# Uneven parts for the 528-token matmuls: 280 and 248 columns, side by side across two PSUM banks

**Profiler page.** The page is one execution under the profiler, slowest core; times in us unless marked ns, Lnnn a source line. Parts: engine busy times, 40 slices in busy tenths (PEclk is TensorE's granted clock), DMA queues, the critical chain, the costliest instruction groups (busy, mean ns, idle before and its releaser), DMA issues.

```text
span 1541.3 us, 29779 instructions
## 1 busy us (share of the span) xinstructions
PE 1526.5 (99%) x12343; PEld 1368.3 (89%) x12343; DVE 1045.9 (68%) x1750; ACT 577.6 (37%) x1038; POOL 360.1 (23%) x333
## 2 busy tenths in 40 slices
PE   9999999999999999999999999998999999999998
PEld 9999999999998899899898898887888988888887
DVE  6656565775867678676887678777615787787346
ACT  5323222353354244434445455472112256541121
POOL 0000000020422124032342124334430043343510
PEclk9999999999999999999999999999999999999999
DMA  5322322323333334323334143554234334562331
GB/s 171 110 83 84 104 88 83 110 82 103 98 115 91 103 102 119 111 84 101 94 112 148 60 136 96 164 159 128 84 108 137 98 114 148 148 169 82 121 125 55
DMA packets 151859, 170.75 MB, mean 111 GB/s; under 512 B 6348, under 2 KB 122480, under 8 KB 151728
## 3 DMA queue, kind: packets, MB, share of 16 engines
q1 hardware_dynamic: 119728, 138.71, 29.4%
q10 hardware_dynamic: 31920, 29.97, 6.6%
q0 software_dynamic: 80, 0.20, 0.0%
HBM read 151.82 MB, written 17.04 MB: 110 GB/s over the span
## 4 chain that ended last, share of the span: by engine, by line
PE 48%; DMA 2%; DVE 1%; issue 0%; ACTq 0%; ACT 0%
PE acc L415 13%; PE acc L417 13%; PE acc L416 13%; PE aux L417 1%; PE aux L416 1%; PE aux L415 1%; PE aux L1420 1%; DMA p_turn<-sqs 1%; DMA pt_second<-p_turn 1%; PE aux L1463 1%; DMA p_turn<-xns 1%; PE aux L1438 1%; PE aux L1439 0%; PE aux L1386 0%; PE aux L643 0%; PE aux L645 0%
## 5 line engine op out<-in xcount | busy, mean ns | idle before, releaser
L415 PE MATMUL acc<-xhis,whi 128*128 128x264 f32 (+2 forms) x1848 | 609.0, 330 | 0.0
L417 PE MATMUL acc<-xhis,wlo 128*128 128x264 f32 (+2 forms) x1848 | 601.9, 326 | 0.0
L416 PE MATMUL acc<-xlos,whi 128*128 128x264 f32 (+2 forms) x1848 | 601.8, 326 | 0.0
L415 PEld LDWEIGHTS acc<-xhis,whi 128*128 128x128 f32 x1848 | 348.1, 188 | 29.5 <-issue 0.6
L417 PEld LDWEIGHTS acc<-xhis,wlo 128*128 128x128 f32 x1848 | 347.9, 188 | 29.2
L416 PEld LDWEIGHTS acc<-xlos,whi 128*128 128x128 f32 x1848 | 348.2, 188 | 27.1
L410 POOL TENSOR_TENSOR wlo<-raw,whi 128x1024 fp32r<-128x1024 f32 x84 | 206.7, 2462 | 371.9 <-DVE whi L2612 371.9
L406 ACT ACTIVATE whi<-raw 128x1024 fp32r<-128x1024 f32 x158 | 164.0, 1048 | 131.5 <-PE acc L417 119.3
L410 DVE TENSOR_TENSOR wlo<-raw,whi 128x1024 fp32r<-128x1024 f32 x81 | 99.8, 1235 | 36.9 <-ACT whi L406 36.7
L2290 DVE TENSOR_TENSOR wlo<-raw,whi 128x1024 fp32r<-128x1024 f32 x77 | 95.0, 1236 | 27.3 <-ACT whi L406 27.1
L2612 DVE CAST whi<-raw 128x1024 fp32r<-128x1024 f32 x84 | 61.4, 733 | 54.0 <-PE acc L417 53.8
(11 more groups left out here) (394 smaller groups left out, 2781.1 us busy)
## 6 DMA issues: line engine op xcount, KB each, us to landing
raw<-in_w_in SPq DMA_DIRECT2D x38, 1024.0 KB, 5.6
raw<-in_hgrn_w_in SPq DMA_DIRECT2D x32, 1024.0 KB, 5.9
raw<-in_pool_w_in SPq DMA_DIRECT2D x15, 1024.0 KB, 5.6
raw<-in_pool_w_out SPq DMA_DIRECT2D x8, 1024.0 KB, 5.0
raw<-in_hgrn_w_out SPq DMA_DIRECT2D x8, 1024.0 KB, 5.1
raw<-in_w_out SPq DMA_DIRECT2D x8, 1024.0 KB, 5.0
v_turn<-vb ACTq DMA_DIRECT2D x8, 544.0 KB, 2.7
raw<-in_pool_w_grp SPq DMA_DIRECT2D x4, 1024.0 KB, 5.1
```

The source lines that it names most:

```text
L415: pe.matmul(dst, stat[0], mov[0], start=first, stop=False)
L416: pe.matmul(dst, stat[0], mov[1], start=False, stop=False)
L417: return pe.matmul(dst, stat[1], mov[0], start=False, stop=last)
```

**Starting point.**

- time, median of 3: 1539.3 us (1537.59 to 1543.49)
- span of the profiled execution: 1541.3 us
- TensorE busy (matmul): 1526.5 us, 99%
- TensorE busy (weight load, overlapped): 1368.3 us, 89%
- VectorE busy: 1045.9 us, 68%
- ScalarE busy: 577.6 us, 37%
- granted TensorE clock: 0.9 of full speed or more in all 40 slices

**Task.**

```
h = concatenate([meta, x], axis=1)               # 16 + 512 tokens
hn = rmsnorm(h, norm_w[0]); v, gate = split(hn @ pool_w_in, 2)
u = (trailing mean of v over 2, 4, 8, 16 tokens) - v
h = h + ((einsum(u, w_grp) * scale) * silu(gate)) @ pool_w_out
hn = rmsnorm(h, norm_w[1]); q, f, i, g = split(hn @ hgrn_w_in, 4)
h = h + (gated linear recurrence of q, f, i) * silu(g) @ hgrn_w_out
```

**Patch.** The parts become 280 and 248 columns. The first lies in the last 280 places of the first bank, the second in the first 248 of the next, so that the 528 sums stand in one contiguous row. VectorE reads that row as one run instead of two halves.

```diff
-TH = T // 2
+TA, TB = 280, 248
+SPLIT = [(0, TA), (TA, TB)]
...
+        def all_of(buf):
+            return buf[:, :, :].rearrange("p b t -> p (b t)")[:, 512 - TA:512 + TB]
+        def part_of(buf, n):
+            return buf[:, 0, 512 - TA:512] if n == 0 else buf[:, 1, 0:TB]
...
-            parts = [(0, 0 if rhs is of_xc else META, SEQ)] if tokens == SEQ else [(0, 0, TH), (1, TH, TH)]
+            parts = [(0, 0 if rhs is of_xc else META, SEQ)] if tokens == SEQ else [(n, t0, w) for n, (t0, w) in enumerate(SPLIT)]
...
-                    mm = products(pe, acc[slot][:, bank, 0:w], (hi[:, k, cols], lo[:, k, cols]),
+                    dst = acc[slot][:, 0, 0:SEQ] if tokens == SEQ else part_of(acc[slot], bank)
+                    mm = products(pe, dst, (hi[:, k, cols], lo[:, k, cols]),
                                   rhs(k, t0, w), k == 0, k == K - 1)
...
         def acc_all(slot):
-            return acc[slot][:, :, 0:TH]
+            return all_of(acc[slot])
...
-                        dve.tensor_tensor(halves(ga[:, n, :]), acc_all(slot), halves(rstd[:, :]),
+                        dve.tensor_tensor(ga[:, n, :], acc_all(slot), rstd[:, :],
                                           ALU.mult).then_inc(acc_done[slot], 1)
```

More of the change, by code:

```diff
@@ L441, in acc_all @@
         def acc_all(slot):
-            return acc[slot][:, :, 0:TH]
-        def halves(ap):
-            return ap.rearrange("p (b t) -> p b t", b=2)
+            return all_of(acc[slot])
         def weighted_hi(act, v, k, wcol):
@@ L463, in inverse_vector @@
             dve.wait_ge(sq_used, 1)
-            dve.tensor_scalar(halves(rstd[:, :]), aux[:, :, 0:TH], EPS, None, ALU.add).then_inc(ms_ready, 1)
+            dve.tensor_scalar(rstd[:, :], all_of(aux), EPS, None, ALU.add).then_inc(ms_ready, 1)
             dve.wait_ge(ms_ready, 1)
@@ L1181, in v_first @@
                     for half in range(2):
-                        high, low = of_x(k, TH * half, TH)
-                        dst = acc[n][:, half, 0:TH]
+                        high, low = of_x(k, *SPLIT[half])
+                        dst = part_of(acc[n], half)
                         pe.matmul(dst, hi[:, k, 0:P], high, start=(k == 0), stop=False)
@@ L1188, in v_first @@
                     for half in range(2):
-                        high, low = of_x(k, TH * half, TH)
-                        pe.matmul(acc[n][:, half, 0:TH], lo[:, k, 0:P], high, start=False, stop=False)
+                        high, low = of_x(k, *SPLIT[half])
+                        pe.matmul(part_of(acc[n], half), lo[:, k, 0:P], high, start=False, stop=False)
             def v_products(n, tiles):
@@ L1197, in v_products @@
                     for half in range(2):
-                        mm = products(pe, acc[n][:, half, 0:TH], (hi[:, k, 0:P], lo[:, k, 0:P]),
-                                      of_x(k, TH * half, TH), k == 0, k == KT - 1)
+                        mm = products(pe, part_of(acc[n], half), (hi[:, k, 0:P], lo[:, k, 0:P]),
+                                      of_x(k, *SPLIT[half]), k == 0, k == KT - 1)
                 return mm
@@ L1232, in third_unit @@
                     for k in range(KT):
-                        mm = products(pe, aux[:, half, 0:TH], (hi[:, k, :], lo[:, k, :]),
-                                      of_x(k, TH * half, TH), k == 0, k == KT - 1)
+                        mm = products(pe, part_of(aux, half), (hi[:, k, :], lo[:, k, :]),
+                                      of_x(k, *SPLIT[half]), k == 0, k == KT - 1)
                     if half == 0:
@@ L1250, in out_a_pair @@
                                 pe.wait_ge(zalo_ready, 4 * G + k + 1)
-                            t0 = TH * half
-                            mm = products(pe, acc[(u + n) % 2][:, half, 0:TH], (hi[:, k, cols], lo[:, k, cols]),
-                                          (zhia[:, k, t0:t0 + TH], zloa[:, k, t0:t0 + TH]), k == 0, k == 3)
+                            t0, w = SPLIT[half]
+                            mm = products(pe, part_of(acc[(u + n) % 2], half), (hi[:, k, cols], lo[:, k, cols]),
+                                          (zhia[:, k, t0:t0 + w], zloa[:, k, t0:t0 + w]), k == 0, k == 3)
                     if tiles[-1] == 3:
@@ L1287, in mean_squares @@
                 for half in range(2):
-                    mm = pe.matmul(aux[:, half, 0:TH], ones_d[:, :], xn[0][:, TH * half:TH * half + TH],
+                    t0, w = SPLIT[half]
+                    mm = pe.matmul(part_of(aux, half), ones_d[:, :], xn[0][:, t0:t0 + w],
                                    start=True, stop=True)
@@ L2121, in evicted @@
                 dve.wait_ge(win_step, 1 + WIN_AT[G] + (G + 3) * max(n - 1, 0))
-                dve.tensor_tensor(halves(vpad[slot][:, META:META + T]), psum, halves(rstd[:, :]), ALU.mult)\
+                dve.tensor_tensor(vpad[slot][:, META:META + T], psum, rstd[:, :], ALU.mult)\
                    .then_inc(acc_done[slot], 1)
-            def halves_of(both):
-                return both[:, :, 0:TH]
             A_KINDS = (["k8"] * 8 + ["k4"] * 6) * 2 + ["k8"] * AHEAD
@@ L2145, in _ @@
                         else:
-                            evicted(slot, G, n, halves_of(aux) if i == 0 and u == 2 else acc_all(slot))
+                            evicted(slot, G, n, all_of(aux) if i == 0 and u == 2 else acc_all(slot))
                         dve.wait_ge(acc_done[slot], done)
@@ L2183, in _ @@
                             dve.wait_ge(zalo_ready, 4 * G + n - 1)
-                        dve.scalar_tensor_tensor(out=halves(pz[slot][:, :]), in0=acc_all(slot),
+                        dve.scalar_tensor_tensor(out=pz[slot][:, :], in0=acc_all(slot),
                                                  scalar=vec1[:, bass.ds(PSC + GT * G + n, 1)],
-                                                 in1=halves(ga[:, n, :]), op0=ALU.mult, op1=ALU.mult)\
+                                                 in1=ga[:, n, :], op0=ALU.mult, op1=ALU.mult)\
                            .then_inc(acc_done[slot], 1)
@@ L2189, in _ @@
                         dve.wait_ge(lin_done, UA + A_UNITS * i + u + 1)
-                        dve.tensor_tensor(halves(h[:, n, :]), acc_all(slot), halves(h[:, n, :]), ALU.add)\
+                        dve.tensor_tensor(h[:, n, :], acc_all(slot), h[:, n, :], ALU.add)\
                            .then_inc(acc_done[slot], 1)
@@ L2271, in b_pair @@
                                 dve.wait_ge(vb_ready, 4 * pair - 2 + 2 * x)
-                        dve.tensor_tensor(halves(dst[:, :]), acc_all(x), halves(rstd[:, :]), ALU.mult)\
+                        dve.tensor_tensor(dst[:, :], acc_all(x), rstd[:, :], ALU.mult)\
                            .then_inc(acc_done[x], 1)
```

**Estimate beforehand.** The prediction took TensorE, busy 1526.5 of 1541.3 us, to bound the kernel. A pair costing 5.8 ns more, over 2,112 pairs, made 12.2 us, nearly all on the path that sets the end: 1551 us, range 1543 to 1557 us.

**Outcome.** Change in run time: +0.28%.

With parts of 280 and 248 columns the kernel takes 1545.59 us (median of 20 runs), against 1540.99 us for the kernel before in as many runs: a ratio of 1.0028, 95% interval 1.0016 to 1.0039, or 4.3 us more (0.0028 x 1541). The direction was forecast, the size was not: 12 us were expected, and 1545.59 us lies inside the range of 1543 to 1557 us, near its low end.

A forecast was written before the change was run, and what follows sets the result against it.

The forecast's parts named there:

- The direction: Whole kernel: slower, 12.2 us more; chance 0.80 of slower by over 0.5%, 0.15 of within 0.5%, 0.05 of faster.
- count the distance between starts: TensorE's matmuls: time between starts tells the cost better than listed durations; 119.4 ns each at 264 columns.
- the eviction doesn't matter: VectorE's evictions: reading the same 528 numbers as one run instead of two moves little, since they wait for TensorE.
- the floor under narrow matmuls: TensorE's starts: a floor near 119.5 ns, plausibly the weight load; 264 columns almost exactly on it, 248 staying on it.
- the wide part: Part of 280 columns on TensorE: rises above the floor, at 0.447 ns per column 125.1 ns.
- the base: Two 264-column matmuls before the change: a pair costs 238.8 ns, from 18 starts at 119.4 ns each.
- the forecast of 5.8 ns a pair: A 280- and 248-column pair on TensorE: 244.6 ns instead of 238.8, 12.2 us over 2,112 pairs.
- this way out: 248 columns fall as far as 280 rise, 110.8 and 125.1 ns: pair 2.9 ns less, about 1533 us; faster 0.05.

**Why the prediction had the direction right and the size wrong.**

**The main cause.** The kernel took 4.3 us more, where the prediction had 12.2. The time goes with the sum of what one wide and one narrow matmul cost TensorE, and that cost isn't a straight line in the columns. From one start to the next, 280 columns take 7.0 ns more than 264 did in the first part (128.9 against 121.9 ns), 248 columns 5.5 ns less in the second (114.7 against 120.2 ns). The pair loses 1.5 ns, and 2,112 pairs on an engine that is busy for 99% of the span make 3.2 us of the measured 4.3 us (interval 2.5 to 6.0). With the same contiguous placement and equal parts of 264 the steps were those of before to 0.1 ns and the ratio 1.0006 (0.9992 to 1.0020), so the widths do it. With 296 and 232 columns the pair lost 9.4 ns and the kernel 19.4 us.

**Right: count the distance between starts.** The listed duration of a matmul (283 ns at 264 columns) is longer than two steps, so it is no price that can be summed. The steps, times their number, gave 19.9 us for 296 and 232 columns where 19.4 us were measured.

**Right: the eviction doesn't matter.** The prediction held that reading the 528 sums as one run would move little. Such an eviction by VectorE takes 706 ns as one run and as two halves, VectorE waits for TensorE both times, and with the contiguous row alone the steps of TensorE stayed the same.

**Wrong: the floor under narrow matmuls.** This is the step that failed. The prediction took the 119.5 ns of 256 columns for a floor on which 264 and 248 columns lie together. The floor is lower: 232 columns cost 112.1 ns, 216 columns 111.7 ns. 248 columns stood at 114.7 ns, 4.8 ns below what was assumed. That 256 and 264 columns cost about the same was no sign of a floor, since another eight columns fewer did bring a gain. The 110 ns at 128 columns, which the prediction had at hand, were near the floor: from 216 to 240 columns the steps are 111 to 113 ns.

**Wrong the other way: the wide part.** 280 columns were priced at the rate of 512 columns, 0.447 ns each, 125.1 ns. They cost 128.9 ns, 0.460 ns each, and 296 columns 139.4 ns, 0.471 ns each: in this stretch a column costs more than in a matmul of 512.

**Wrong: the base.** 18 starts from one stretch, which has none of the slow steps, gave 119.4 ns for 264 columns. Over the trace the first parts have 121.9 and the second 120.2 ns, so the pair of before costs 242.1 instead of 238.8 ns. The three errors together take the forecast of 5.8 ns a pair to 1.5: less 3.3 for the base, less 4.8 for the narrow part, plus 3.8 for the wide one.

**The direction was luck in part.** With 248 columns at their measured 114.7 ns and 280 columns at the forecast 125.1 ns the pair would cost 239.8 ns, 2.3 ns less than before, and the kernel would be faster. The sign came out right because the wide part was priced too low as well. The prediction had named this way out, a narrow part that falls about as far as the wide one rises, and gave a faster kernel a chance of 0.05; the narrow part did fall 5.5 ns against a rise of 7.0.

**What the floor may be.** From 216 to 240 columns the steps stay at 111 to 113 ns. The Trainium skill, TensorE: Matmul & The Clock Gate, section LDWEIGHTS, prices a weight load in ns as its columns divided by 1.2; for 128 columns that is an estimate of 107 ns. The measured floor lies near it, which makes the weight load the likely floor; no run here varied the weights, so this isn't shown. The same page of the Trainium skill, section Back-to-back issue gap, says that in a stream where each matmul follows its weight load the spacing is set by both together, and gives for an isolated matmul a straight line in the columns; by that line alone every split of 528 columns would cost the same, and the runs here, from 241.9 to 251.5 ns a pair, disagree. The 131 ns that it gives for 512 columns in a sustained stream aren't seen either: this trace has 229 ns over 8 starts, with float32r.

**What to carry to other kernels.**

Where TensorE is busy throughout and each matmul comes with its own weight load, read the cost of a width from the distance between starts over the whole trace, apart for each place in the loop, before a tile is split unevenly: a split gains nothing from its narrow part once that is on the floor, here from 240 columns down and near 112 ns, while the wide part pays for its added columns. A floor is found from a much narrower matmul, not from two neighbours that happen to agree. A difference of 1.5 ns in a step of 120 counts when it comes 2,112 times.

**What the runs showed of the hardware that was not expected.**

Between 256 and 304 columns the cost doesn't rise evenly: in the run in which each unit of the pooling mixer took its own split of the 528 columns, 264 columns as first part cost 121.1 ns and 272 cost 123.7, then 280 cost 128.5, 288 cost 133.1, 296 cost 138.9 and 304 again 138.7 ns. From 280 to 296 columns that is 0.65 ns per column ((138.9 - 128.5) / 16), more than the 0.447 ns of the stream at 512 columns. The cost of 256 columns depends on where they stand: 114.2 ns as first part in that run, 117.3 ns as first part in the kernel with 256 and 272 throughout, 119.8 ns as second part in the run with many splits (steps over 165 ns left out in all three). By the start times the steps settle within the first few matmuls of a part and then keep repeating, at 113, 113, 114 ns in the cheap parts of 256 columns, at 120 ns in the dear ones, and at 140 ns in the first parts of 296 columns: the same width can run at several levels, which can differ by 7 ns. Neither the steps nor this dependence are explained by what was run.
